# Results of seven of eight expert groups go to tokens by a scatter through DRAM

**Profile.** One profiled execution on the slowest core, in us unless ns is written; L12 is line 12 of the kernel. 1 busy time (PEld: TensorE's weight loads), 2 busy tenths in 40 slices (PEclk: granted clock), 3 DMA queues, 4 the chain that ended last, 5 costly groups with the idle time before them and its releaser, 6 DMA issues.

```text
span 1244.1 us, 17912 instructions
## 1 busy us (share of the span) xinstructions
PE 1121.7 (90%) x7450; PEld 751.3 (60%) x7450; DVE 499.4 (40%) x1229; ACT 322.4 (26%) x608; POOL 48.2 (4%) x94
## 2 busy tenths in 40 slices
PE   2799999797888999999996999888888999999996
PEld 1599777574556555555545999555556555555444
DVE  0676452344335233433335333455234234333234
ACT  1574211121022111111114443544222211111114
POOL 0200000300110000000002002000010000000000
PEclk9699999997898999999998999899988999999998
DMA  9933222898560999999993444898750999999841
GB/s 281 311 102 102 69 67 68 245 328 289 220 253 30 419 378 388 375 367 377 369 325 101 147 158 141 283 319 305 268 225 2 410 391 373 377 378 367 357 187 45
DMA packets 122883, 317.17 MB, mean 255 GB/s; under 512 B 9136, under 2 KB 93136, under 8 KB 96166
## 3 DMA queue, kind: packets, MB, share of 16 engines
q1 hardware_dynamic: 115652, 304.87, 66.6%
q0 software_dynamic: 2336, 7.84, 2.0%
q10 hardware_dynamic: 4802, 3.18, 1.1%
HBM read 309.37 MB, written 6.49 MB: 254 GB/s over the span
## 4 chain that ended last, share of the span: by engine, by line
PE 81%; DVE 12%; issue 2%; ACT 2%; DMA 1%; SPq 1%; POOL 1%; ACTq 0%; DVEq 0%; POOLq 0%
PE bank L1566 18%; PE bank L1148 11%; PE bank L1587 9%; PE bank L1529 6%; PE bank L1604 4%; PE bank L1112 3%; PE bank L1199 3%; PE bank L1234 3%; PE bank L1113 3%; PE bank L1114 3%; DVE arena L2052 2%; PE bank L1191 2%; DVE xT L2058 2%; PE bank L1107 1%; PE bank L1547 1%
## 5 line engine op out<-in xcount | busy, mean ns | idle before, releaser
L1566 PE MATMUL bank<-arena 128*64 128x512 f32 x768 | 225.2, 592 | 0.5 <-DVE gslot L2509 0.5
L1566 PEld LDWEIGHTS bank<-arena 128*64 128x64 f32 x768 | 71.7, 137 | 108.7 <-issue 108.0
L1725 ACT ACTIVATE arena<-bank 128x512 f32<-128x512 f32 (+7 forms) x159 | 78.6, 525 | 205.6 <-PE bank L1535 49.4
L1587 PE MATMUL bank<-ring,scratch 128*64 128x512 f32 x512 | 118.6, 606 | 1.1 <-ACT scratch L1725 1.1
L1566 PE MATMUL bank<-ring,arena 128*64 128x512 f32 x256 | 112.5, 592 | 0.0
L1112 PE MATMUL bank<-hTh,wh 128*128 128x320 f32 x304 | 97.0, 319 | 10.8 <-DVE hTl L2109 9.7
L1148 PE MATMUL bank<-hT,ring 128*128 128x320 f32 x352 | 98.0, 435 | 0.6 <-issue 0.6
L2058 DVE SCALAR_TENSOR_TENSOR xT<-bank,mod,xT 128x256 f32<-128x256 f32 x144 | 69.2, 480 | 66.4 <-PE bank L1148 55.7
L1113 PE MATMUL bank<-hTl,wh 128*128 128x320 f32 x304 | 95.7, 315 | 0.0
L1114 PE MATMUL bank<-hTh,wl 128*128 128x320 f32 x304 | 95.6, 315 | 0.0
L2058 DVE SCALAR_TENSOR_TENSOR scratch<-scratch,gslot,bank 128x256 f32<-128x256 f32 x32 | 21.7, 679 | 163.3 <-ACT scratch L1964 163.3
(11 more groups left out here) (314 smaller groups left out, 1681.4 us busy)
## 6 DMA issues: line engine op xcount, KB each, us to landing
ring<-in_w_exp_down_dram SPq DMA_DIRECT2D x64, 1024.0 KB, 9.2
arena<-in_w_exp_gate_dram SPq DMA_DIRECT2D x48, 1024.0 KB, 9.0
arena<-in_w_exp_up_dram SPq DMA_DIRECT2D x48, 1024.0 KB, 11.0
ring<-in_w_ada_dram SPq DMA_DIRECT2D x44, 1024.0 KB, 9.9
ring<-in_w_exp_gate_dram SPq DMA_DIRECT2D x16, 1024.0 KB, 11.2
ring<-in_w_exp_up_dram SPq DMA_DIRECT2D x16, 1024.0 KB, 10.6
ring<-in_w_in_even_dram SPq DMA_DIRECT2D x14, 1024.0 KB, 7.1
ring<-in_w_qkv_odd_dram SPq DMA_DIRECT2D x8, 1024.0 KB, 5.8
```

The costliest lines, as they stand in the source:

```text
L1566: ins = pe.matmul(bank[0][SLOTS * w:SLOTS * w + SLOTS, :].rearrange("p (w f) -> p w f", w=2), hg[:, q % 2, c, s0:s0 + SLOTS], weights[w][: ...
L1587: ins = pe.matmul(bank[2 + d][rows, :], hidT[:, P * f + SLOTS * w:P * f + SLOTS * w + SLOTS], x[:, w, D * f + 512 * d:D * f + 512 * d + 51 ...
L1725: return act.activation(dst, src, ACT.Copy)
```

**Starting point.**

| what | value |
|---|---|
| time, median of 3 runs | 1249.55 us (1247.78 to 1249.72) |
| profiled execution, its own time | 1245.94 us |
| its span | 1244.1 us |
| TensorE busy | 1121.7 us (90%), mean granted clock 0.95 |
| VectorE, ScalarE, GpSimd busy | 40%, 26%, 4% |
| share of the chain that ended last | PE 81%, DVE 12%, issue 2%, DMA 1% |
| gate_up (L1566) on that chain | 18% |
| down (L1587), gather (L1529), spread (L1604) | 9%, 6%, 4% |
| moved from and to DRAM | 317.17 MB |

**Computes.**

```
def hier_moe(h, w_rg, b_rg, w_re, b_re, w_gate, w_up, w_down):
    ...
    p_top, g_top = lax.top_k(p_group, 1)              # one group of 4
    ...
    w_top, e_top = lax.top_k(p_in, TOP_K_IN_GROUP)    # two experts of its 8
    ...
    gate = g_onehot[:, :, None] * (p_top * gate_in)[:, None, :]
    for gi in range(N_GROUPS):
        hid = jax.nn.silu(jnp.einsum('td,edf->tef', x, w_gate[gi])) * jnp.einsum('td,edf->tef', x, w_up[gi])
        y = y + jnp.einsum('tef,efd->td', hid * gate[:, gi, :, None], w_down[gi])
...
    x = x + g2 * hier_moe(h, ...)                     # g2 by condition, for every feature
```

**Modification.** In the first pass over the experts (`first_pass`; the further passes, for an expert with over 64 tokens, keep the old form), the result of pairs 0 to 13 is no longer spread by TensorE. A second column of the gate matmul gives every slot the number of its row (token, plus 320 for a token's second expert) in a DRAM tensor of 640 rows, zeroed early in the program. GpSimd sends a pair's rows there by an indirect DMA; a slot without a token has a number out of bounds. After the last of these, the rows are read back, the two of a token are added on GpSimd, turned by TensorE (`fold`) and added to `xT` by VectorE, in the last pair and after it. The last group is spread as before.

TensorE's order becomes gate_up of the next pair, turn, gather, down, with two PSUM banks for gate and up in turn; the weights are loaded in that order. The old results of `y` need no split, so ScalarE and VectorE copy one half each. In the first mixer the loads of the old states are issued ahead of some copies on GpSimd, and no longer wait for `bx`.

```diff
+FAR = PAIRS - 2
+ROW_BIAS = 4096.0
...
+    out["row"] = np.arange(P)[:, None] + P * np.arange(3)[None, :] + 1.0 - ROW_BIAS
...
+        def far_rows(k):
+
+            return farA[:, k % 3, 0, :] if k % 3 < 2 else farB[:, 0, :]
...
+        def twin_at(k, j):
+
+            if j < 2:
+                return 2 * k + j if k < 2 else 3 * k - 1 + j
+            return 3 * k + 4 if k < PAIRS - 1 else 3 * PAIRS - 1
+
+        USER = {twin_at(k, j): (k, j) for k in range(PAIRS) for j in range(3)}
...
-            k, part = (n - unit_of[f"moe{l}"]) // 6, (n - unit_of[f"moe{l}"]) % 6
-            sp.wait_ge(moe["gate_up" if part < 4 else "down"], PAIRS * l + k + 1)
+            k, j = USER[(n - unit_of[f"moe{l}"]) // 2]
+            sp.wait_ge(moe["gate_up" if j < 2 else "down"], PAIRS * l + k + 1)
...
+        GU_BANKS = (0, 1)
+        GATES_BANK = 7
+        fold_rows = [hg[:, 0, :, :].rearrange("p c s -> p (c s)").rearrange("p (x d) -> p x d", x=2),
+                     farA[:, 1, :, :]]
+
+        def buffer_sent(eng, l, k):
+
+            eng.wait_ge(scattered[k % 3], 16 * (SCATTERS[k % 3] * l + k // 3))
+
+        def gathered_next(k):
+
+            return (k // 2 + 1, 2) if k % 2 == 0 else ((k + 3) // 2, 0)
...
-                for k in range(PAIRS):
-                    for j, (view, e) in enumerate(expert_parts(k)):
-                        n = base + 6 * k + j
+                for x in range(3 * PAIRS):
+                    k, j = USER[x]
+                    for w, (view, e) in enumerate(expert_parts(k)[2 * j:2 * j + 2]):
+                        n = base + 2 * x + w
                         wait_slot(sp, n)
                         sp.dma_start(place_of(n), view[NG * NE * l + e])\
                           .then_inc(unit_loaded[slot_of[n]], 16)
...
+            for l in range(2):
+                pool.dma_start(combine[l].ap().rearrange("(a p) d -> p a d", p=P),
+                               I["amasks"][:, NACONST:NACONST + D].unsqueeze(1).to_broadcast([P, 2 * T // P, D]))\
+                    .then_inc(zeroed, 16)
+
+            def first_pass(l):
+
+                for k in range(FAR):
+                    pool.wait_ge(moe["gate_taken"], QUADS * l + k // 2 + 1)
+                    pool.wait_ge(moe["y_hi"], PAIRS * l + k + 1)
+                    pool.wait_ge(moe["y_lo"], PAIRS * l + k + 1)
+                    pool.indirect_dma_start(combine[l].ap(), bass.IndirectOffsetOnAxis(rows_of[:, k:k + 1], 0),
+                                            far_rows(k), None, bounds_check=2 * T - 1,
+                                            oob_is_err=False).then_inc(scattered[k % 3], 16)
+                for b in range(3):
+                    pool.wait_ge(scattered[b], 16 * SCATTERS[b] * (l + 1))
+                pool.wait_ge(moe["gate_up"], PAIRS * l + FAR)
+                for t in range(2):
+                    for x in range(2):
+                        pool.dma_start(fold_rows[t][:, x, :], combine[l].ap()[T * x + P * t:T * x + P * t + P])\
+                            .then_inc(fold_loaded[t], 16)
+                for t in range(2):
+                    pool.wait_ge(fold_loaded[t], 32 * (l + 1))
+                    pool.tensor_tensor(fold_rows[t][:, 0, :], fold_rows[t][:, 0, :], fold_rows[t][:, 1, :], ALU.add)\
+                        .then_inc(fold_summed, 1)
+                pool.wait_ge(folded, 3 * l + 1)
+                for x in range(2):
+                    pool.dma_start(fold_rows[0][0:NS, x, :], combine[l].ap()[T * x + NP_:T * x + T])\
+                        .then_inc(fold_loaded[2], 16)
+                pool.wait_ge(fold_loaded[2], 32 * (l + 1))
+                pool.tensor_tensor(fold_rows[0][0:NS, 0, :], fold_rows[0][0:NS, 0, :], fold_rows[0][0:NS, 1, :], ALU.add)\
+                    .then_inc(fold_summed, 1)
...
             after(pool, "act", ("ext", 11))
-            after(pool, "dve", ("bx", 3))
             s27 = stg.rearrange("p (m r) -> p m r", m=12)
             s18 = stgb.rearrange("p (m r) -> p m r", m=4)
             pool.tensor_copy(s27[:, :, 0:3], ext[:, :, EP - 3:EP])
             for m in range(12):
-                pool.tensor_copy(s27[:, m, 3:27].rearrange("p (b j) -> p b j", b=NB), exts[:, m, :, ES - 3:ES])
+                ins = pool.tensor_copy(s27[:, m, 3:27].rearrange("p (b j) -> p b j", b=NB), exts[:, m, :, ES - 3:ES])
+            link(ins)
+            after(pool, "dve", ("conv", 11))
+            for h in range(H):
+                pool.dma_start(states[:, :, h, :], I["state_a_ssm"][0, :, h].rearrange("b k v -> k b v"))\
+                    .then_inc(ld_states, 16)
+            after(pool, "dve", ("bx", 3))
             pool.tensor_copy(s18[:, :, 0:2], bx[:, :, EP - 2:EP])
             for m in range(4):
                 ins = pool.tensor_copy(s18[:, m, 2:18].rearrange("p (b j) -> p b j", b=NB), bxs[:, m, :, ES - 2:ES])
             result("pool", "stg", ins)
 
-            after(pool, "pool", "stg")
-            after(pool, "dve", ("conv", 11))
-            for h in range(H):
-                pool.dma_start(states[:, :, h, :], I["state_a_ssm"][0, :, h].rearrange("b k v -> k b v"))\
-                    .then_inc(ld_states, 16)
...
+            def first_pass(l):
+
...
+                def slot_gates(q):
+                    if q:
+                        pe.wait_ge(moe["gate_taken"], QUADS * l + q)
+                    else:
+                        after(pe, "dve", f"gates{l}")
+                    for h in range(2):
+                        for t, (a, n) in enumerate(TT):
+                            for w in range(2):
+                                s0, e = P * h + SLOTS * w, 4 * q + 2 * h + w
+                                ins = pe.matmul(bank[GATES_BANK][SLOTS * w:SLOTS * w + SLOTS, 2 * h:2 * h + 2],
+                                                perm[0:n, q % 2, t, s0:s0 + SLOTS].bitcast(F32),
+                                                gates[0:n, t, e:e + NG * NE + 1:NG * NE], start=(t == 0), stop=(t == 2))
+                    ins.then_inc(moe["slot_gate"], 1)
+
...
+                def gate_up(k):
+                    q, h = divmod(k, 2)
+                    if k >= 2:
+                        pe.wait_ge(moe["hidT"], PAIRS * l + k - 1)
+                    weights = []
+                    for w in range(2):
+                        x, loaded = expert_twin(l, k, w)
+                        for s, n in loaded:
+                            pe.wait_ge(s, n)
+                        weights.append(x.rearrange("p w (c f) -> p c w f", c=C))
+                    for c in range(C):
+                        if h == 0:
+                            pe.wait_ge(moe["odd" if c // 2 % 2 else "even"], 2 * QUADS * l + 2 * q + c // 4 + 1)
+                        for w in range(2):
+                            s0 = P * h + SLOTS * w
+                            ins = pe.matmul(bank[GU_BANKS[h]][SLOTS * w:SLOTS * w + SLOTS, :].rearrange("p (w f) -> p w f", w=2),
+                                            hg[:, q % 2, c, s0:s0 + SLOTS], weights[w][:, c], start=(c == 0), stop=(c == C - 1))
+                    ins.then_inc(moe["gate_up"], 1)
+
...
+                def turn(k):
+                    pe.wait_ge(moe["hid"], PAIRS * l + k + 1)
+                    for f in range(2):
+                        ins = pe.transpose(bank[GU_BANKS[k % 2]][:, P * f:P * f + P], hid[:, P * f:P * f + P], I_(P))
+                    ins.then_inc(moe["turned"], 1)
+
...
+                def down(k):
+                    x, loaded = expert_twin(l, k, 2)
+                    for s, n in loaded:
+                        pe.wait_ge(s, n)
+                    pe.wait_ge(moe["hidT"], PAIRS * l + k + 1)
+                    if k:
+                        pe.wait_ge(moe["y_hi"], PAIRS * l + k)
+                        pe.wait_ge(moe["y_lo"], PAIRS * l + k)
+                    for f in range(2):
+                        for d in range(2):
+                            for w in range(2):
+                                rows = slice(SLOTS * w, SLOTS * w + SLOTS)
+                                ins = pe.matmul(bank[2 + d][rows, :], hidT[:, P * f + SLOTS * w:P * f + SLOTS * w + SLOTS],
+                                                x[:, w, D * f + 512 * d:D * f + 512 * d + 512], start=(f == 0), stop=(f == 1))
+                    ins.then_inc(moe["down"], 1)
+
...
+                def fold(t):
+                    pe.wait_ge(fold_summed, 3 * l + t + 1)
+                    if t:
+                        pe.wait_ge(fold_added, 3 * l + t)
+                    for m in range(C):
+                        if t < 2:
+                            ins = pe.transpose(bank[5 + m // 4][:, P * (m % 4):P * (m % 4) + P],
+                                               fold_rows[t][:, 0, P * m:P * m + P], I_(P))
+                            continue
+                        ins = pe.transpose(bank[5][:, NS * m:NS * m + NS], fold_rows[0][0:NS, 0, P * m:P * m + P], I_(NS))
```

(179 more changed lines are left out.)

152 lines of the change are left out of this document (113 added, 39 removed).

**Effect.** The edit saved 3.1% of the run time.

The kernel after the change took 1209.39 us (median of 4 runs, 1202.19 to 1217.87); the kernel before took 1248.66 us beside it. The ratio is 0.9689, with a 95% interval of 0.9611 to 0.9766: faster, by 39 us and not by the 69 us of the prediction, and 0.39 us above the predicted range.

The account below looks back on a forecast made before the run. TensorE sets the experts' pace; after the change the weight loads, at 420 GB/s, nearly bind. Net 32 us a layer, 64 us in both, and 5 us for early states: 1249.6 - 64 - 5, about 1181 us, range 1163 to 1209 us.

Parts of the forecast that it names:

- the 69 us of the prediction: Whole program: 64 us net from the experts of both layers and 5 us from the early states, off 1249.6 us.
- The price of spread and of turning the table: Experts, on TensorE's path: about 6.1 us a group removed, so seven groups give 43 us a layer.
- the fear of 20 us each: GpSimd's scatter: over 20 us per indirect DMA, 14 taking 280 us, time about 1285 us; chance of slower 0.05.
- The 5.34 us in which TensorE stood for the old states: TensorE's wait for the old states, of which issuing their loads early takes up to 5.34 us; 5 in the sum.
- loads and TensorE together should end near 617 us: Layer's experts: loads alone end at 610 us, TensorE's last down at 613 us, both together near 617 us.
- The scattered rows were called few: Experts' DMA traffic: two rows per token, 2.6 MB a layer written and as much read back.
- 6 and 2 us a layer: Layer's end: some 6 us for the fold, less what lies under the last down; 2 us for GpSimd's DRAM round trip.

**Why the prediction was wrong in its size.**

**The main cause.** Taking the spread of seven groups off TensorE shortened its work from the first gate_up (the matmuls for gate and up) of a layer to the end of the last one by 46 us (253.5 us in layer 0 before; 207.6 us after the change when half the weights' bytes are left out, so that nothing waits on them). But the kernel could use only 26 us of it: the stretch took 227.2 us, because the weight loads became the limit at 420 GB/s. The same cut of bytes saved 39 us of the whole program in the changed kernel and nothing in the kernel before (ratio 1.0038).

**What was right.** The price of spread and of turning the table was 43 us a layer. Some of the 46 us in the stretch is work that the new order moved behind the last gate_up (one `down` of 3.65 us); with the end of the layer counted in, and with half the weights' bytes and the fold left out, layer 0 took 42.4 us and layer 1 44.7 us less than before, so the price was right. That the change would be faster, and that the loads would come close to binding, was right. GpSimd kept pace with the scatter: an indirect DMA held its queue for 0.96 us at each issue, and it mostly waited for the next result; the fear of 20 us each did not come true. The 5.34 us in which TensorE stood for the old states are gone from the trace: the 64 matmuls behind it start at once, and take 1.96 us instead of 3.22 us.

**The step that failed: "loads and TensorE together should end near 617 us".** It gave the 84 loads of a layer 210 us from the first free place on, so that they would end at 610 us, and with about 9 us for what follows the last gate_up it meant a stretch of some 214 us. The stretch was 227.2 us in both layers, 13 us longer, 25 us in the two; and the loads took 223.4 us in layer 0 (400.8 to 624.2 us) and 221.7 us in layer 1, 13 and 12 us longer. Two things are in it:

- The scattered rows were called few (2.6 MB a layer; 2.3 MB moved) and left out of the loads' sum, though the loads were at their ceiling. 2.3 MB at 420 GB/s are 5.5 us; with the indirect DMAs taken out of a kernel that had no fold, the stretch fell from 227 to 219.8 us, some 7 us a layer, and the loads' own time from 223.5 to 213.9 us in layer 0 and from 221.4 to 214.1 us in layer 1.
- The other 4 us are the weights alone: they do not run at the ceiling from the first free place on. From 400 to 410 us the changed kernel's loads moved 325 GB/s, which costs 2 us; the other 2 us were not taken apart.

TensorE's work in the stretch also took 212.8 us at a mean granted clock of 0.98, where it takes 207.6 us at 1.00. The waits are not shown to be the cause of this: the clock was 0.99 in layer 1 of the kernel before too, where TensorE did not wait for loads, and the stretch there took 255.2 us for the same work as layer 0's 253.5 us.

The Trainium skill gives 435 GB/s as the ceiling of the fabric between the DMA engines and SBUF ("DMA: Bandwidth & Descriptors", Specifications), and says in "Where 436 GB/s comes from" that for loads from HBM the limit is about 358 GB/s, though it notes a measured 425 GB/s beside that. The trace is near the first and not the second: 420 to 422 GB/s over stretches of 30 us.

**The fold was sized too small as well.** The fold reads the scattered rows back, adds them on GpSimd and turns them on TensorE. Its work at the end and GpSimd's round trip through DRAM were allowed 6 and 2 us a layer, less what lies under the last down, which left some 5.5 us in the net; no row was given for the 2 us. Without the fold the program took 1193.4 us instead of 1209.4, so it costs 16 us; without it in the kernel with half the bytes it was 17.7 us. It is not spread evenly: in the traces layer 0 up to layer 1's first gate_up was 16.1 us shorter without it, layer 1's end 5.0 us. In layer 0 the fold waited 15.8 us for GpSimd, and in layer 1 6.2 us. Of this difference 8 us are the next layer's loads, which fill the DMA engines while the fold reads (share 1.00 to 1.09 below): with those held back, the reads landed in 3.8 to 6.5 us instead of 7 to 9 us, and the waits in layer 0 fell to 7.6 us. TensorE's granted clock fell around the two waits as well, as these windows of the changed kernel show (length, then busy time of PE, PEld, DVE, ACT and POOL, granted clock, DMA share, GB/s):

```profile
628.00:632.00 4.00, 0.00 (x0) 0.00 (x0) 0.00 (x0) 0.00 (x0) 0.73 (x1) 0.61 1.05 397
632.00:636.00 4.00, 2.35 (x10) 1.87 (x12) 0.34 (x2) 0.00 (x0) 3.02 (x2) 0.50 1.02 327
636.00:640.00 4.00, 4.00 (x14) 1.12 (x12) 1.82 (x8) 0.00 (x0) 1.97 (x3) 0.61 1.09 328
...
644.00:648.00 4.00, 0.00 (x0) 0.00 (x0) 1.42 (x6) 0.00 (x0) 0.40 (x1) 0.74 1.09 242
648.00:652.00 4.00, 2.02 (x12) 1.90 (x13) 0.83 (x2) 0.00 (x0) 1.93 (x1) 0.50 1.00 327
```

For the greater part at 0.50, 1.2 GHz, the last down, from 635.6 us on, took 5.4 us instead of 3.6 us.

**The sum by what the runs showed.** In the experts TensorE alone needs 207.6 us a layer after the change, the weights add some 12 us and the scatter some 7 us, so the stretch gains 26.3 us in layer 0 and 27.9 us in layer 1, where the forecast had about 39 us. Behind it, layer 0 up to layer 1's first gate_up is 15.6 us longer than before and layer 1's end 7.0 us, nearly all of it the fold. The start of the program, up to the first gate_up, is 0.2 us longer in the two profiled executions. That makes 26.3 + 27.9 - 15.6 - 7.0 - 0.2 = 31.4 us, the difference of the two profiled spans (1244.1 and 1212.7 us). The medians differ by 39 us. The start explains this as far as is known: it ran at the low clock in the profiled execution after and not in the one before, and between traces with a like clock there the changed kernels reach the first gate_up 5 to 8 us earlier (at the low clock 393.6 and 396.3 us against 401.4 us in the kernel before with half the experts' weight bytes, which does the same up to there as the kernel before; at the higher one 387.0 to 388.7 us against 393.5 us in the kernel before).

**What stays open.** Undoing the early states alone was not tried. That they bring their 5.3 us is read from the wait that is gone; the 5 to 8 us at a like clock agree with it, but hold everything that the change does up to there.

**What to carry to other kernels.**

When work is taken off the engine that sets the pace, work out the next limit with all that it must carry, what the change adds included: here loads at 375 GB/s beside a ceiling of 420 GB/s left about a tenth to win, and the change spent a part of that on rows of its own. A reduction that goes through DRAM should have its round trip behind work that does not need it, and not beside the loads of the next stage, which share its DMA engines; here 8 us of its wait came of them, though no run shows it hidden in full. Cutting the bytes of a transfer by half, with the rest unchanged, tells in one run whether the loads or the engine bind; the same cut in the kernel before says whether that is new.

**What the runs showed of the hardware that was not expected.**

- Identical work at the program's start ran at different granted clocks. From 30 to 66 us TensorE's granted clock was 0.50 in the profiled runs of the changed kernel as it is and without the fold, but 0.72 to 0.76 in those with half the bytes, with half the bytes and no fold, with the next layer's loads held back, and without fold and scatter, and 0.72 in the kernel before. In the kernel before with half the bytes, whose work is the same up to there, it was 0.50. So it does not follow the change. The first gate_up began at 393.6 and 396.3 us in the two changed kernels with the low clock, and at 387.0 to 388.7 us in the four with the higher one; the kernel before began it at 393.5 us with the higher one and, with half the bytes, at 401.4 us with the low one.
- Small scattered writes cost the loads more than their bytes do at the ceiling: some 7 us of the stretch in each layer for 2.3 MB, where 420 GB/s gives 5.5 us.
